# First attention: outputs of four units in quarters of a PSUM bank, reciprocals and gate products for four at once, two finishes every second step

## The diff under test

The output of unit m of the first attention goes to quarter m % 4 of an output bank, so that a bank holds four units. VectorE takes the reciprocals of four row sums in one operation and multiplies them with four gates in one operation; for that the row sums are written in an order (`nsa_col`) that matches the gates' layout. Finishes come in twos: of each four, two at step 4q+7 and two at step 4q+9. The wait for a free output bank stands at the first unit of each four. In the second attention each output keeps a bank of its own (`share=1`), one reciprocal serves the two row sums of a head, and the product with lambda moves to the first unit's finish. `S_B`, `T_B` and `O_B` are the banks of logits, transposes and outputs.

```diff
--- before.py
+++ after.py
@@ -1054,7 +1054,11 @@
 
         S_B, T_B, O_B = (0, 1), (2, 3), (6, 7)
 
-        def pe_attention(e, u0, units, logits, values, PX, PT, first_free, between, both=0):
+        def out_part(m, share):
+            q = m % share
+            return PS[O_B[m // share % 2]][:, 128 * q:128 * q + 128]
+
+        def pe_attention(e, u0, units, logits, values, PX, PT, first_free, between, both=0, share=1):
 
             N = len(units)
             for n in range(N + 3):
@@ -1085,16 +1089,15 @@
                     x.then_inc(s("p_t"), 1)
                 if n >= 3:
                     m = n - 3
-                    z = m % 2
                     e.wait_ge(s("a_pt"), u0 + m + 1)
-                    if m >= 2:
-                        e.wait_ge(s("v_fin"), u0 + m - 1)
-                    else:
-                        for sem, v in first_free.get(O_B[z], ()):
+                    if m >= 2 * share and m % share == 0:
+                        e.wait_ge(s("v_fin"), u0 + m - share)
+                    elif m % share == 0:
+                        for sem, v in first_free.get(O_B[m // share], ()):
                             e.wait_ge(s(sem), v)
-                    values(e, units[m], PS[O_B[z]], PT[z]).then_inc(s("p_o"), 1)
-
-        def act_attention(e, u0, units, RS, NM, LG, PX, PT, between):
+                    values(e, units[m], out_part(m, share), PT[m % 2]).then_inc(s("p_o"), 1)
+
+        def act_attention(e, u0, units, sum_of, NM, LG, PX, PT, between):
             N = len(units)
             for n in range(N + 3):
                 z = n % 2
@@ -1111,14 +1114,13 @@
                     if n >= 2:
                         e.wait_ge(s("p_t"), u0 + n - 1)
                     e.activation(PX[z][:, 0:w], LG[z][:, 0:w], ACT.Exp, bias=NM[:, z:z + 1], scale=-1.0,
-                                 accum_out=RS[:, n:n + 1]).then_inc(s("a_ex"), 1)
+                                 accum_out=sum_of(n)).then_inc(s("a_ex"), 1)
                 between(e, n)
 
-        def dve_attention(e, u0, units, bias_of, finish, NM, LG, between):
-            N = len(units)
-            for n in range(N + 4):
+        def dve_attention(e, u0, units, bias_of, finish, NM, LG, between, steps, finished):
+            for n in range(steps):
                 z = n % 2
-                if n < N:
+                if n < len(units):
                     w = 128 * (units[n][0] + 1)
                     e.wait_ge(s("p_s"), u0 + n + 1)
                     if n >= 2:
@@ -1126,9 +1128,8 @@
                     e.tensor_tensor_reduce(out=LG[z][:, 0:w], in0=PS[S_B[z]][:, 0:w], in1=bias_of(units[n])[:, 512 - w:512],
                                            scale=-1.0, scalar=3e38, op0=ALU.add, op1=ALU.min, accum_out=NM[:, z:z + 1]
                                            ).then_inc(s("v_lg"), 1)
-                if n >= 4:
-                    m = n - 4
-                    finish(e, m, units[m], PS[O_B[m % 2]])
+                for m in finished(n):
+                    finish(e, m, units[m])
                 between(e, n)
 
         def nothing(e, n):
@@ -1152,20 +1153,31 @@
         def nsa_values(e, u, ps, pt):
             i, h, br = u
             for j in range(i + 1):
-                x = e.matmul(ps[:, 0:128], pt[:, j * 128:(j + 1) * 128], (VS, VWG)[br][:, j, 0:128], start=(j == 0), stop=(j == i))
+                x = e.matmul(ps, pt[:, j * 128:(j + 1) * 128], (VS, VWG)[br][:, j, 0:128], start=(j == 0), stop=(j == i))
             return x
 
-        def nsa_finish(e, m, u, ps):
+        def nsa_col(m):
+
+            i, h, br = NSA[m]
+            return m - m % 4 + 2 * (i > 1) + br if i in (0, 3) else m - m % 4 + 2 * (i - 1) + br
+
+        def nsa_finish(e, m, u):
             i, h, br = u
             g = h // 4
+            ps = out_part(m, 4)
             dst = MA[:, i, h * 64:(h + 1) * 64]
-            e.wait_ge(s("a_ex"), m + 1)
-            e.reciprocal(RI[:, m:m + 1], RS[:, m:m + 1]).then_inc(v_c.sem, v_c.up())
-            e.wait_ge(v_c.sem, v_c.n)
-            e.tensor_tensor(RI[:, m:m + 1], RI[:, m:m + 1], GATE[:, i, h, 1 + br:2 + br], ALU.mult).then_inc(v_c.sem, v_c.up())
-            e.wait_ge(s("p_o"), m + 1)
-            e.wait_ge(v_c.sem, v_c.n)
-            e.scalar_tensor_tensor(dst, ps[:, 64 * g:64 * g + 64], RI[:, m:m + 1], dst, ALU.mult, ALU.add).then_inc(s("v_fin"), 1)
+            if m % 4 == 0:
+                e.wait_ge(s("a_ex"), m + 4)
+                e.reciprocal(RI[:, m:m + 4], RS[:, m:m + 4]).then_inc(v_c.sem, v_c.up())
+                e.wait_ge(v_c.sem, v_c.n)
+                ri = RI[:, m:m + 4].rearrange("p (i b) -> p i b", i=2)
+                e.tensor_tensor(ri, ri, GATE[:, (0 if i == 3 else 1):4:(3 if i == 3 else 1), h, 1:3][:, 0:2], ALU.mult).then_inc(v_c.sem, v_c.up())
+                e.wait_ge(s("p_o"), m + 4)
+                e.wait_ge(v_c.sem, v_c.n)
+            if m % 4 == 2:
+                e.wait_ge(s("v_fin"), m)
+            c = nsa_col(m)
+            e.scalar_tensor_tensor(dst, ps[:, 64 * g:64 * g + 64], RI[:, c:c + 1], dst, ALU.mult, ALU.add).then_inc(s("v_fin"), 1)
 
         def pe_nsa_between(e, n):
             if n == 31:
@@ -1200,7 +1212,7 @@
             e.wait_ge(s("v_ks"), 4)
             first = {0: [("v_cl", 7)], 1: [("v_cl", 8)], 2: [("a_cp", 4)], 3: [("v_co", 4)], 6: [("a_win", AT["a_v"] + 3)],
                      7: [("a_win", AT["a_v"] + 4)]}
-            pe_attention(e, 0, NSA, nsa_logits, nsa_values, PX, PT, first, pe_nsa_between)
+            pe_attention(e, 0, NSA, nsa_logits, nsa_values, PX, PT, first, pe_nsa_between, share=4)
 
         def act_nsa_between(e, n):
             if n < 16 and n % 2 == 0:
@@ -1230,7 +1242,7 @@
             e.wait_ge(s("p_ct"), 4)
             e.wait_ge(s("p_co"), 4)
             e.wait_ge(s("v_cr"), 4)
-            act_attention(e, 0, NSA, RS, NM, LG, PX, PT, act_nsa_between)
+            act_attention(e, 0, NSA, lambda m: RS[:, nsa_col(m):nsa_col(m) + 1], NM, LG, PX, PT, act_nsa_between)
 
         def dve_nsa_between(e, n):
             if n < 16 and n % 2 == 1:
@@ -1276,7 +1288,13 @@
             e.wait_ge(s("p_co"), 4)
             e.wait_ge(s("a_ce"), 4)
             e.wait_ge(s("v_co"), 4)
-            dve_attention(e, 0, NSA, lambda u: BF[:, u[1], :], nsa_finish, NM, LG, dve_nsa_between)
+
+
+            def finished(n):
+                q, k = (n - 7) // 4, (n - 7) % 4
+                return (4 * q + k, 4 * q + k + 1) if n >= 7 and k % 2 == 0 else ()
+
+            dve_attention(e, 0, NSA, lambda u: BF[:, u[1], :], nsa_finish, NM, LG, dve_nsa_between, 70, finished)
 
 
 
@@ -1799,24 +1817,26 @@
         def diff_values(e, u, ps, pt):
             i, h, c = u
             for j in range(i + 1):
-                x = e.matmul(ps[:, 0:128], pt[:, j * 128:(j + 1) * 128], Z[:, j, 1024 + h * 128:1152 + h * 128],
+                x = e.matmul(ps, pt[:, j * 128:(j + 1) * 128], Z[:, j, 1024 + h * 128:1152 + h * 128],
                              start=(j == 0), stop=(j == i))
             return x
 
-        def diff_finish(e, m, u, ps):
+        def diff_finish(e, m, u):
             i, h, c = u
+            ps = out_part(m, 1)
             dst = MX[:, i, h * 128:(h + 1) * 128]
-            e.wait_ge(s("a_ex"), UD + m + 1)
-            e.reciprocal(RI2[:, m:m + 1], RS2[:, m:m + 1]).then_inc(v_c.sem, v_c.up())
-            e.wait_ge(v_c.sem, v_c.n)
             if c == 0:
+                e.wait_ge(s("a_ex"), UD + m + 2)
+                e.reciprocal(RI2[:, m:m + 2], RS2[:, m:m + 2]).then_inc(v_c.sem, v_c.up())
+                e.wait_ge(v_c.sem, v_c.n)
+                e.tensor_scalar(RI2[:, m + 1:m + 2], RI2[:, m + 1:m + 2], LM[:, 5:6], None, ALU.mult).then_inc(v_c.sem, v_c.up())
                 e.wait_ge(s("p_o"), UD + m + 1)
-                e.tensor_scalar(dst, ps[:, 0:128], RI2[:, m:m + 1], None, ALU.mult).then_inc(s("v_fin"), 1)
+                e.tensor_scalar(dst, ps, RI2[:, m:m + 1], None, ALU.mult).then_inc(s("v_fin"), 1)
                 return
-            e.tensor_scalar(RI2[:, m:m + 1], RI2[:, m:m + 1], LM[:, 5:6], None, ALU.mult).then_inc(v_c.sem, v_c.up())
             e.wait_ge(s("p_o"), UD + m + 1)
             e.wait_ge(v_c.sem, v_c.n)
-            e.scalar_tensor_tensor(dst, ps[:, 0:128], RI2[:, m:m + 1], dst, ALU.mult, ALU.add).then_inc(s("v_fin"), 1)
+            e.wait_ge(s("v_fin"), UD + m)
+            e.scalar_tensor_tensor(dst, ps, RI2[:, m:m + 1], dst, ALU.mult, ALU.add).then_inc(s("v_fin"), 1)
             if m < 31:
                 return
             e.wait_ge(s("v_fin"), UD + m + 1)
@@ -1912,7 +1932,7 @@
         def act_diff(e):
             e.wait_ge(s("p_xt"), XT["qk"] + 8)
             e.wait_ge(s("v_rot"), 4)
-            act_attention(e, UD, DIFF, RS2, NM2, LG2, PX2, PT2, act_diff_between)
+            act_attention(e, UD, DIFF, lambda m: RS2[:, m:m + 1], NM2, LG2, PX2, PT2, act_diff_between)
             act_mx_high(e, 3)
 
         def dve_mx_mean(e, i):
```

(2 more changed lines are left out.)

## The program it belongs to

```python
# first attention: 8 heads, blocks of 128 queries; two of its three branches ("s" and "w")
lg_s = einsum("bgrqd,bgqkd->bgrqk", qb, kb) + bias_grouped(rel_bias, d_s)
p_s = masked_softmax(lg_s, (d_s >= 0)[:, :, None])      # exp(l - max) / sum
o_s = einsum("bgrqk,bgqkd->bgrqd", p_s, vb)
...
o_w = einsum("bgrqk,bgkd->bgrqd", p_w, vwb)
o = gb[..., 0:1] * o_c + gb[..., 1:2] * o_s + gb[..., 2:3] * o_w
# second attention: 4 heads, two softmaxes each
a = softmax(s, axis=-1)
w = a[:, :, 0] - lam * a[:, :, 1]
o = einsum('bhqk,bhkv->bhqv', w, vt)
```

## The kernel as it stood

| | |
|---|---|
| median of 3 runs | 2136.6 us (2132.85 to 2138.85) |
| span of the profiled execution | 2138.6 us |
| PE busy, matmul | 2081.3 us (97%) |
| DVE (VectorE) busy | 1537.0 us (72%) |
| ACT (ScalarE) busy | 1384.6 us (65%) |
| chain that ended last | PE 91%, DVE 4%, issue 2% |

### Profiler output for the unedited kernel

How to read it: one execution, slowest core, us unless ns; L and a number is a source line. 1 busy time by engine, 2 the same in 40 slices (tenths; PEclk the granted TensorE clock), 3 DMA queues, 4 the chain that set the end, 5 groups by cost and what they waited for, 6 DMA issues and landing times.

```text
span 2138.6 us, 31785 instructions
## 1 busy us (share of the span) xinstructions
PE 2081.3 (97%) x10593; PEld 1727.7 (81%) x10593; DVE 1537.0 (72%) x1825; ACT 1384.6 (65%) x1874; POOL 194.7 (9%) x232
## 2 busy tenths in 40 slices
PE   7998899999999999989999999999999999999998
PEld 7887788888888887768888888888888888888877
DVE  4246844333333677688989898989898989898984
ACT  3147634222323446468888888888888888888863
POOL 0000000000000000111111111111111111111110
PEclk9999999999999999989999999999999999999999
DMA  5141012222323221379999999999999999999971
GB/s 188 56 156 60 4 68 103 92 94 87 108 99 121 97 91 40 144 259 364 378 363 377 367 368 369 373 367 373 366 370 373 370 372 369 366 372 368 376 255 40
DMA packets 86560, 511.27 MB, mean 239 GB/s; under 512 B 17285, under 2 KB 18905, under 8 KB 28890
## 3 DMA queue, kind: packets, MB, share of 16 engines
q1 hardware_dynamic: 71312, 487.61, 60.6%
q0 software_dynamic: 9680, 17.33, 3.2%
q10 hardware_dynamic: 5498, 5.39, 0.9%
HBM read 503.44 MB, written 23.07 MB: 246 GB/s over the span
## 4 chain that ended last, share of the span: by engine, by line
PE 91%; DVE 4%; issue 2%; DMA 1%; ACT 1%; ACTq 0%; POOL 0%; SPq 0%; DVEq 0%; POOLq 0%
PE PS L2597 16%; PE PS L2599 16%; PE PS L2598 16%; PE PS L255 10%; PE PS L257 10%; PE PS L256 10%; PE PS L2480 1%; PE PS L2594 1%; PE PS L2607 1%; PE PS L1155 1%; PE PS L1867 1%; DVE AR L1126 1%; PE PS L1084 1%; DMA AR<-ffn_norm 0%; PE PS L1795 0%
## 5 line engine op out<-in xcount | busy, mean ns | idle before, releaser
L2474 DVE TENSOR_TENSOR WL<-RING,WH 128x2048 fp32r<-128x2048 f32 x385 | 873.6, 2288 | 96.3 <-ACT WH L2454 93.0
L2454 ACT ACTIVATE WH<-RING 128x1024 fp32r<-128x1024 f32 x770 | 806.3, 1059 | 161.5 <-PE PS L2599 155.9
L2597 PE MATMUL PS<-WH,RA 128*128 128x512 f32 x1540 | 629.1, 409 | 2.1 <-ACT AR L2505 2.1
L2599 PE MATMUL PS<-WH,RA 128*128 128x512 f32 x1540 | 601.0, 390 | 0.0
L2598 PE MATMUL PS<-WL,RA 128*128 128x512 f32 x1540 | 600.7, 390 | 0.0
L2599 PEld LDWEIGHTS PS<-WH,RA 128*128 128x128 f32 x1540 | 289.6, 188 | 61.8
L2597 PEld LDWEIGHTS PS<-WH,RA 128*128 128x128 f32 x1540 | 290.9, 189 | 57.6 <-issue 2.2
L2598 PEld LDWEIGHTS PS<-WL,RA 128*128 128x128 f32 x1540 | 290.2, 188 | 58.2
L255 PE MATMUL PS<-WH,RA 128*128 128x512 f32 (+2 forms) x592 | 229.4, 387 | 3.6 <-DVE WL L245 2.4
L257 PE MATMUL PS<-WH,RA 128*128 128x512 f32 (+2 forms) x592 | 226.0, 382 | 0.0
L256 PE MATMUL PS<-WL,RA 128*128 128x512 f32 (+2 forms) x592 | 225.8, 382 | 0.0
(11 more groups left out here) (396 smaller groups left out, 2279.0 us busy)
## 6 DMA issues: line engine op xcount, KB each, us to landing
RING<-w_experts SPq DMA_DIRECT2D x390, 1024.0 KB, 7.4
RING<-w_front SPq DMA_DIRECT2D x60, 1024.0 KB, 4.9
X<-x SPq DMA_DIRECT2D x4, 512.0 KB, 5.9
acc_scr<-X SPq DMA_DIRECT2D x4, 512.0 KB, 5.7
xs_scr<-AR SPq DMA_DIRECT2D x4, 512.0 KB, 3.6
X<-acc_scr SPq DMA_DIRECT2D x4, 512.0 KB, 5.3
out<-X SPq DMA_DIRECT2D x8, 256.0 KB, 2.0
AR<-AR ACTq DMA_DIRECT2D x12, 128.0 KB, 2.3
```

Of the source, the lines that this page charges most:

```text
L2454: e.activation(WH[:, m % 3, v], RING[:, m % 6, v], ACT.Copy).then_inc(s("m_hi"), 1)
L2474: e.tensor_tensor(WL[:, m % 3, :], RING[:, m % 6, :], WH[:, m % 3, :].bitcast(F32), ALU.subtract).then_inc(s("m_lo"), 1)
L2597: e.matmul(PS[bank][:, :], lhs[0][:, kr + k, :], WH[:, m % 3, c], start=(sel is None and kr == 0 and k == 0), stop=False)
L2599: x = e.matmul(PS[bank][:, :], lhs[1][:, kr + k, :], WH[:, m % 3, c], start=False, stop=(stop and k == 3))
```

## Measured

The kernel needs nearly the same time, 0.48% less.

| | before | after |
|---|---|---|
| device time, median | 2136.1 us (4 runs) | 2126.8 us (4 runs, 2123.2 to 2128.0) |
| span of the profiled execution | 2138.6 us | 2121.3 us |
| VectorE busy, instructions | 1537.0 us, 1825 | 1519.4 us, 1713 |
| first attention, first logits to last output matmul | 176.1 to 279.6 us | 175.5 to 268.7 us |
| second attention, the same | 798.8 to 866.2 us | 789.4 to 856.6 us |

The changed kernel takes 0.9952 of the time before, 95% interval 0.9938 to 0.9967: 10.3 us less, 7.0 to 13.2; the medians differ by 9.3 us. The first attention, up to the start of its last output matmul, is 10.3 us shorter in the traces (103.5 and 93.2 us), the second 0.2 us.

A forecast was written before the change was run, and what follows sets the result against it. VectorE was taken to pace most of the first attention, with TensorE and ScalarE binding after the change. Terms -5.9, -2, -0.5 and, for the second attention, -1 sum to -9.4 us: 2127 us, range 2120 to 2134.

The forecast's parts named there:

- That VectorE sets the pace there: First attention, most of its span: VectorE busy 10.3 and 10.7 us of 12 in two stretches between 188 and 236 us.
- the output bank as the reason why TensorE idles: First attention: TensorE idles 11.4 us waiting for the finish, as an output bank comes free only one step before needed.
- A little over a third of the freed 20 us shortens the span: First attention: 48 reciprocals and products removed free about 20 us of VectorE; little over a third shortens the span.
- 188 to 236 us: -5.9 us, at 7.3 matmuls per us: First attention: 307 matmuls in 48 us at 6.4 per us would take 42.1 us at 7.3, -5.9 us.
- The last 20 us -2, the start and the dense stretch -0.5: First attention: its last 20 us, also held by a weight split, give -2 us; start and dense stretch -0.5 us.
- TensorE was full in the dense stretch: First attention, 236 to 260 us: extra matmuls between the units keep TensorE itself full, 91 per 12 us.
- The second attention: -1: Second attention: VectorE loses 16 reciprocals, but TensorE idles only 3.0 us for VectorE at its logits, so -1 us.
- What follows moves up whole: After the attentions: the rest is bound by TensorE and starts earlier by the whole gain.
- Slower by 9 us if the pairs held back the row reduction: First attention: paired finishes delay the next row reduction by 0.28 us at 32 steps: +9, 2146 us; chance of slower 0.03.

## Review

### Why the prediction was right, and where its terms were off

The prediction was 2127 us, 9.4 us less than before; measured were 2126.8 us for 2136.1 us, ratio 0.9952 (0.9938 to 0.9967). The total is this near in part by luck: the first attention gave 1.3 to 1.9 us more than the 8.4 us that the prediction gave it, while the second attention gave 0.2 us instead of 1 and the stretch between the two lost 1.5 us.

**The main cause.** The first attention was held by VectorE's queue together with TensorE's wait for output banks; the change relieves both, and TensorE then sets the pace. Before, every unit's finish (reciprocal, gate product, scale-and-add, each waiting for the one before) took 0.65 us of VectorE ahead of the next row reduction; after, 0.32 us. The chain of waits from 188 to 236 us went 44.5% through the row reduction and the finish; after the change the row reduction had 2.4% and the finish no part in it. The first attention fell from 103.5 us (102.9 in a second trace) to 93.2 us, which is where the kernel's gain comes from.

**How it divides.** Most clearly in units 17 to 32, where every trace has the full clock and the whole change takes 3.4 us off 24.3 us. Four output banks instead of two, with VectorE's work unchanged, took 1.1 us off them. With 48 reciprocals and products and their waits left out and the banks as before, it was 2.0 us. So the freed bank alone gives about a third and the shorter finish alone just under six tenths, and together they are worth a little more than their sum of 3.1 us. The first 32 units say the same with more noise: 2.0 to 2.5 us, 3.0 to 3.6 us, and 5.9 to 6.4 us for the whole change. Over the whole stage the shorter finish alone gave 5.9 to 6.5 us (97.0 us). With quarter banks and pairs but a reciprocal and a product for each unit, the first attention took 95.3 us, 7.6 to 8.2 us less; there VectorE's part fell too, to 0.52 us a unit, as three of four products are no longer waited for. Quarter banks with VectorE's work left as it was were not run. One scale-and-add at each step in place of two every second step gave 93.1 us for 93.2: the pairs themselves give nothing.

**That VectorE sets the pace there.** Right: taking away some of its operations alone gave 5.9 to 6.5 us. It named the output bank as the reason why TensorE idles (11.4 us in the waits); that was only partly so. With four banks the wait fell to 5.2 us but ScalarE's wait for the row reduction rose from 5.1 to 10.4 us, and 2.0 to 2.5 us were gained in the units that had them. A wait listed at one semaphore moved to another on the same slow queue.

**A little over a third of the freed 20 us shortens the span.** Too low: 9.7 to 10.3 us did, about half, by the freed bank and the queue together. The share was not what the forecast was added up from either, as its terms for this stage, 8.4 us, are 42% of 20. The 20 us themselves were right: 0.65 less 0.32 us for 64 units is 21 us.

**188 to 236 us: -5.9 us, at 7.3 matmuls per us.** Right. The stretch held 304 matmuls before and holds 345 after, 7.2 per us, with TensorE busy 45.98 of 48 us; at that rate 304 matmuls take 42.3 us, 5.7 us less. The first 32 units, about the same work, took 5.9 to 6.4 us less.

**The last 20 us -2, the start and the dense stretch -0.5.** Low by about 1 to 2 us. The last 32 units took 45.6 us after, 50.3 and 49.3 us in the two traces before, 3.7 to 4.7 us less. The step that failed is that TensorE was full in the dense stretch, from 236 to 260 us. That holds for its first 12 us only; from 248 to 260 us of the kernel before TensorE was busy 11.46 of 12 us:

```profile
248.00:260.00 12.00, 11.46 (x91) 10.32 (x90) 9.67 (x45) 9.19 (x27) 0.00 (x0) 1.00 0.01 1
```

The third quarter of the units, 33 to 48, which has the extra matmuls, went from 25.2 to 23.5 us with the same 179 matmuls. TensorE was busy 23.95 us in it before and 23.48 us after, so most of the 1.6 us had been idle time. The last quarter went from 25.1 (24.1 in the second trace) to 22.1 us.

**The second attention: -1.** Mis-sized: 67.4 us before, 67.2 after. VectorE's busy time there fell by 3.1 us, but TensorE, with other matmuls filled in between, was busy 64.8 of 67.5 us. Its wait for the row reduction at the logits was 3.0 us before and 3.1 after:

```profile
798.80:866.30 67.50, 64.80 (x444) 53.31 (x444) 50.14 (x175) 48.13 (x140) 3.04 (x3) 1.00 0.09 32
```

```profile
789.40:856.70 67.30, 64.55 (x444) 53.28 (x444) 47.04 (x161) 47.86 (x140) 3.04 (x3) 1.00 0.09 32
```

The line is the second attention, before and after: us of TensorE, its weight load, VectorE and ScalarE busy.

**What follows moves up whole.** Not quite. From the last output matmul of the first attention to the first logits of the second the kernel took 519.2 us in both traces before and 520.7 after. After an idle stretch of TensorE at 328 to 332 us its granted clock fell to 0.57 for the next 4 us; in both traces of the kernel before it stayed full there:

```profile
328.00:332.00 4.00, 1.84 (x15) 1.40 (x14) 1.29 (x2) 3.25 (x5) 0.00 (x0) 1.00 0.10 37
332.00:336.00 4.00, 4.00 (x22) 4.00 (x23) 2.55 (x4) 1.41 (x3) 0.00 (x0) 0.57 0.26 98
```

The first number after the stretch is TensorE's busy time, 1.84 of 4 us, and the clock stands third from the end. The fall fits the 1.5 us that were given back of the 9.7. Three other kernels with a first attention of 93.1 to 97.0 us showed one such fall between the two attentions as well, at the same or another place, and took 520.7 to 520.8 us there. It isn't the faster stage that brings the fall: the kernel with four banks, with a first attention of 102.3 us, had two of them there and took 522.3 us.

**Slower by 9 us if the pairs held back the row reduction.** Didn't happen: with one finish at each step the stage took the same time (93.1 and 93.2 us). A second scale-and-add also costs 0.20 us start to start and not its 0.28 us, 6.4 us at 32 steps.

**The spans of the traces.** They differ by 17.3 us and not 9.3. From the last output matmul of the second attention to the kernel's end it took 1272.4 us before, but 1265.2 us in a second trace of the same kernel, and 1264.7 us after. The mean granted clock of the 70 us that follow the second attention (from 870 us before, from 860 us after) was 0.80 in the first, 0.90 in the other two.

**Why the finishes wait for four.** The changed kernel lets VectorE read a bank when TensorE has written all four of its outputs, so the first finish of four stands at step 4q+7, three steps later than before. The Trainium skill says in "PSUM — Partial Sum Buffer", section "PSUM bank collisions raise a hardware error", that two engines may not access one bank in the same partitions at once, even in other columns. No run here shows such an overlap. No run finishes quarter banks earlier either, so what the later finish costs is not measured; in the changed kernel no output matmul waited for a scale-and-add.

### What to carry to other kernels

Where an in-order engine serves several stages of a pipeline, count what its small dependent operations hold ahead of the next long one, start to start and not by busy time: here 0.65 us for 0.60 us of operations, of which batching four units and leaving out the waits between them took half. A wait for a buffer on such an engine can be the same queue under another name; here giving the buffer alone took 2.0 to 2.5 us off 32 units, and the rest showed up at the next semaphore. Don't write off the buffer for that: beside the shorter queue it was worth its full part (1.1 and 2.0 us alone, 3.4 us together in 16 units). The limit is the next engine: TensorE was busy 9.81 and 10.00 us of 12 in two stretches before, and 11.88 and 11.35 in the same ones after. And read "full" over the whole stretch, not off its first 12 us.

### What the runs showed of the hardware

- A VectorE operation that waits for the result in front of it starts 0.19 us (product behind reciprocal) or 0.26 us (scale-and-add behind product) after that one's start; one with no wait started 0.08 us after a product. Both are seen in the kernel with a reciprocal and a product for each unit, for the same two operations: behind a product of 0.16 us the wait cost 0.18 us. The Trainium skill advises in "VectorE: DVE Perf Modes", section "Rules for kernel authors", to minimize the number of operations and not the semaphores. The count mattered here, with 48 reciprocals and products fewer, but the traces differ on the second half: without the wait the next operation started earlier.
- The granted clock fell to half for 3.4 us at a time, and an idle stretch of TensorE in front of it doesn't tell when. After 1.84 of 4 us busy it fell to 0.57 for the next 4 us in the changed kernel, and after 1.85 at the same place in the one without pairs. In the two traces of the kernel before TensorE was busy 1.69 and 1.70 us of the 4 us from 264 us on; behind it the clock fell to 0.59 in the first and stayed full in the second. So two traces of one kernel differ by such falls, and their spans by 8.4 us. What decides whether it falls is not shown.
